# Transposing normalised rows by DMA in place of TensorE in a hybrid decoder block

## The chip, the cores and the metric

The kernel runs on all 8 cores of one Trainium2 chip; each core computes one of the 8 sequences, and the cores do not exchange data. A core has five engines with instruction streams of their own: PE (TensorE, matmuls), ACT (ScalarE), DVE (VectorE), POOL (GpSimd) and SP (SyncE, which here only issues DMAs). The metric is the device time of the slowest core, in microseconds (us).

## The reference

One decoder layer on x of shape (8, 4096, 1024). What is computed, cut to what matters:

```python
h = rms_norm(x, norm1_pre) * (1.0 + scale1) + shift1
z = h @ w_in                                   # 1024 -> 512 (u), 512 (v), 512 (pool)
y_a = spatial_gating(z[..., :1024], ...)       # gelu, layer norm of v, mix in chunks of 128
y_b = multiscale_pool(z[..., 1024:], ...)      # trailing means over 2, 4, 8, 16 tokens
mix = jnp.concatenate([y_a, y_b], axis=-1) @ w_out
x = x + gate1 * rms_norm(mix, norm1_post)
h = rms_norm(x, norm2_pre) * (1.0 + scale2) + shift2
f = jnp.square(jax.nn.relu(h @ w_fc1)) @ w_fc2 # 1024 -> 4096 -> 1024
x = x + gate2 * rms_norm(f, norm2_post)
```

shift, scale and gate come from a vector c per sequence: `silu(c) @ w_ada + b_ada`. So they are one value per channel for the whole of a core's work.

## The kernel before

**Tiles.** A core's 4096 tokens are 16 tiles of 256 (two halves s of 128 rows). At the start w_ada is streamed through ACT, DVE and PE to get shift, scale and gate (some 200 us), and w_in, w_out and fc1 are loaded into SBUF for good. fc2's weights do not fit: they pass through `fc2buf`, three slabs of 512 KB, 16 slabs per tile. In tile 0 POOL loads them as float32 and casts, and SP writes them to the DRAM tensor `fc2s`; later tiles read `fc2s` back.

**Two generators.** `mixer(i)` computes the first sub-layer of tile i and the second norm; `ffn(i)` the MLP. mixer(0) runs alone. Then the program text interleaves ffn(i) with mixer(i+1): each of 16 steps of ffn emits fc1(jp), fc2(jp-2) and the load of a later slab, and from the second step on one piece of the mixer follows. Every engine runs its instructions in that text's order; `Sched` adds semaphore waits from the reads and writes that each operation names. Nothing is reordered at run time.

**Where the rows are transposed.** A matmul contracts over partitions, so normalised rows (128 tokens on partitions, 1024 channels) must become channels on partitions. `norm_A` (L338) takes sums of squares on ACT and 1/rms on DVE, `norm_A2` (L345) scales x into the bf16 tile `hbf`, half 0 on ACT (L346), half 1 on DVE (L348). `norm_B` (L352) transposes 8 blocks of 128x128 for each half on PE into a PSUM bank (L359), and evicts them with one multiply and add per channel, half 0 on ACT (L368), half 1 on DVE (L377), into `hP` (two buffers, by the tile's parity). Each mixer calls norm_B twice:

- **in the middle** of the FFN beside it: after fc1(4), fc2(2) and a slab load; w_in's matmuls (L407, L450, L465) read `hP` one step later, after fc1(5) and fc2(3);
- **at the tile's end**: after fc1(15) and fc2(13); then only fc2(14) and fc2(15) stand before fc1(0) of the next tile, which reads this `hP`.

After fc2(15) ACT squares the four banks (L655), DVE multiplies them by the gate (L661), computes 1/rms and adds to x (L673), and SP stores the tile (L679). The load of the tile after next (L212, `x_load`, emitted before the mixer's piece in the fourth step) writes the buffer of the tile stored before, so it waits on SP for that store to land.

**SP's queue** carries, in the text's order: slab loads (each waits for the fc2 that frees its buffer), the store of the tile, the load of x.

Of the kernel before, what the change touches and what calls it, by code (L numbers as in the profile page):

```python
# [16 lines left out]
PE, ACT, DVE, POOL, SP = "pe", "act", "dve", "pool", "sp"  # L17
# [61 lines left out]
def build(NT=16):  # L79
    S = NT * T  # L80
    nc = bass.Bass("TRN2", target_bir_lowering=False)
    dt_in = lambda name, shape: nc.dram_tensor(name, shape, F32, kind="ExternalInput").ap()
# [4 lines left out]
    bspb_d = dt_in("bspb", [128, 512])  # L87
    mask_d = dt_in("mask", [128, 512])
    wspT_d = dt_in("wspT", [128, 512])
    ident_d = dt_in("ident", [128, 128])  # L90
    wpool_d = dt_in("wpool", [128, 512])
    bada_d = dt_in("bada", [1, 6144])
    wada_d = dt_in("wada", [128, 8 * 6144])
# [7 lines left out]
    sc = Sched()  # L101
# [3 lines left out]
    with contextlib.ExitStack() as _st:  # L105
# [3 lines left out]
        fc2buf = _st.enter_context(nc.sbuf_tensor("fc2buf", [128, 3, 2, 1024], BF16))  # L109
        wsp_sb = _st.enter_context(nc.sbuf_tensor("wsp_sb", [128, 4, 128], BF16))  # L110
        wpool_sb = _st.enter_context(nc.sbuf_tensor("wpool_sb", [128, 4, 128], BF16))
        ident = _st.enter_context(nc.sbuf_tensor("ident_sb", [128, 128], BF16))
        ones = _st.enter_context(nc.sbuf_tensor("ones_sb", [128, 128], F32))
        gp1 = _st.enter_context(nc.sbuf_tensor("gp1", [128, D], F32))
        gp2 = _st.enter_context(nc.sbuf_tensor("gp2", [128, D], F32))
# [19 lines left out]
        ps = _st.enter_context(nc.psum_tensor("ps", [128, 8, 512], F32))  # L135
        B = {}

        def buf(name):
            if name not in B:
                B[name] = Buf(name)  # L140
            return B[name]

        def bank(b):
            return ps[:, b, :]

        def bank_bf(b):
            return ps[:, b, :].bitcast(BF16)

        def Bps(b):
            return buf("ps%d" % b)  # L150
# [18 lines left out]
        def rstd_chain(src_ap, src_bufs, n, inv_d, tag):  # L169
# [7 lines left out]
            def chain():  # L177
# [24 lines left out]
               writes=[buf("Bt")])  # L202
        sc.dma(SP, lambda e: e.dma_start(out=vg[:, 0, :], in_=wspT_d[:, :]), "c_ws", writes=[buf("vg0")])
        sc.dma(SP, lambda e: e.dma_start(out=vg[:, 1, :], in_=mask_d[:, :]), "c_mk", writes=[buf("vg1")])
        sc.dma(POOL, lambda e: e.dma_start(out=ident[:], in_=ident_d[:, :]), "c_id", writes=[buf("ident")])
        sc.dma(POOL, lambda e: e.dma_start(out=wpool_sb[:].rearrange("p g d -> p (g d)"), in_=wpool_d[:, :]),
               "c_wp", writes=[buf("wpool")])
        def x_load(i):
# [6 lines left out]
        for hh in range(2):  # L215
            sc.dma(POOL, lambda e, hh=hh: e.dma_start(out=w_in_sb[:, hh * 4:(hh + 1) * 4, :],
                                                      in_=win_v[:, hh * 4:(hh + 1) * 4, :]),
# [4 lines left out]
              reads=[buf("cv")], writes=[buf("s_th")])  # L222
        sc.op(DVE, lambda e: e.tensor_scalar(out=sm[:, c_hf:c_hf + 8], in0=sm[:, c_th:c_th + 8], scalar1=1.0,
                                             scalar2=0.5, op0=ALU.add, op1=ALU.mult),
              reads=[buf("s_th")], writes=[buf("s_hf")])
        sc.op(DVE, lambda e: e.tensor_tensor(out=sm[:, c_sc:c_sc + 8], in0=sm[:, c_hf:c_hf + 8],
                                             in1=cv[:, C_C:C_C + 8], op=ALU.mult),
              reads=[buf("s_hf"), buf("cv")], writes=[buf("s_sc")])
# [4 lines left out]
        for b in range(24):  # L233
# [26 lines left out]
            def mm_mod(e, b=b, pr=pr, accv=accv):  # L260
# [31 lines left out]
        for q in range(4):  # L292
# [16 lines left out]
              reads=[buf("vg0"), buf("vg1")], writes=[buf("vg0")])  # L309
        sc.op(ACT, lambda e: e.activation(out=wsp_sb[:].rearrange("p h t -> p (h t)"), in_=vg[:, 0, :], func=AF.Identity),  # L310
              reads=[buf("vg0")], writes=[buf("wsp")])
        sc.op(PE, lambda e: e.matmul(ps[:, 1, :], lhsT=ones[:, :], rhs=vg[:, 0, :], start=True, stop=True),
              reads=[buf("vg0"), buf("ones")], writes=[Bps(1)])
# [21 lines left out]
        MB = (6, 7)  # L335
# [15 lines left out]

        def norm_B(dstT, dstT_buf, gcol, shcol):  # L352
            for s in range(2):
                mb = MB[s]

                def tr(e, s=s, mb=mb):
                    ins = None
                    for k in range(8):
                        ins = e.transpose(out=bank_bf(mb)[:, k * 128:(k + 1) * 128],  # L359
                                          in_=hbf[:, s, k * 128:(k + 1) * 128], identity=ident[:])  # L360
                    return ins
                sc.op(PE, tr, reads=[buf("hbf_%d" % s), buf("ident")], writes=[Bps(mb)])

                if s == 0:
                    def ev(e, s=s, mb=mb):
                        ins = None
                        for k in range(8):
                            ins = e.activation(out=dstT[:, k, s * 128:(s + 1) * 128],  # L368
                                               in_=bank_bf(mb)[:, k * 128:(k + 1) * 128], func=AF.Identity,
                                               scale=mc[:, gcol + k:gcol + k + 1], bias=mc[:, shcol + k:shcol + k + 1])  # L370
                        return ins
                    sc.op(ACT, ev, reads=[Bps(mb)] + MODB, writes=[buf(dstT_buf + "_%d" % s)])
                else:
                    def ev(e, s=s, mb=mb):
                        ins = None
                        for k in range(8):
                            ins = e.tensor_scalar(out=dstT[:, k, s * 128:(s + 1) * 128],  # L377
                                                  in0=bank_bf(mb)[:, k * 128:(k + 1) * 128],
                                                  scalar1=mc[:, gcol + k:gcol + k + 1],
                                                  scalar2=mc[:, shcol + k:shcol + k + 1], op0=ALU.mult, op1=ALU.add)  # L380
                        return ins
                    sc.op(DVE, ev, reads=[Bps(mb)] + MODB, writes=[buf(dstT_buf + "_%d" % s)])

        def mixer(i):
            slot = i % 3
# [6 lines left out]
            norm_A2(slot, r1, br1)  # L392
            yield
            norm_B(hT, "hP%d" % (i % 2), G1, SH1)
            yield
            if i > 0:
# [353 lines left out]
def _host_inputs(inputs, NT=16):  # L750
    f = lambda a: np.ascontiguousarray(np.asarray(a, dtype=np.float32))
    S = NT * T
    x = f(inputs["x"])
    c = f(inputs["c"])
    pmaj = lambda w: np.ascontiguousarray(f(w).reshape(8, 128, -1).transpose(1, 0, 2).reshape(128, -1))
    col = lambda v, n: np.ascontiguousarray(f(v).reshape(n, 128).T)
    rc = np.zeros((4, 16), np.float32)
    for g in range(4):
        w = 2 << g
        for t in range(16):  # L760
            rc[g, t] = 1.0 / min(t + 1, w)
    shared = {
        "n1pb": np.ascontiguousarray(np.broadcast_to(f(inputs["norm1_post"])[None, :], (128, D))),
        "n2pb": np.ascontiguousarray(np.broadcast_to(f(inputs["norm2_post"])[None, :], (128, D))),
        "bspb": np.ascontiguousarray(np.broadcast_to(f(inputs["b_spatial"]).reshape(1, 512), (128, 512))),
        "mask": np.ascontiguousarray(np.tile(np.triu(np.ones((128, 128), np.float32)), (1, 4))),
        "wspT": np.ascontiguousarray(f(inputs["w_spatial"]).transpose(2, 0, 1).reshape(128, 512)),
        "ident": np.eye(128, dtype=np.float32),
        "wpool": np.ascontiguousarray(f(inputs["w_pool"]).transpose(1, 0, 2).reshape(128, 512)),
        "bada": f(inputs["b_ada"]).reshape(1, 6144),  # L770
        "wada": np.ascontiguousarray(f(inputs["w_ada"]).reshape(8, 128, 24, 256).transpose(1, 2, 0, 3).reshape(128, -1)),
        "w_in": pmaj(inputs["w_in"]),
        "w_out": pmaj(inputs["w_out"]),
        "w_fc1": pmaj(inputs["w_fc1"]),
        "w_fc2": f(inputs["w_fc2"]),
    }
    in_maps = []
    for b in range(x.shape[0]):
        cvec = np.zeros((128, NCV), np.float32)
        cvec[:, C_C:C_C + 8] = col(c[b], 8)  # L780
        cvec[:, C_N1:C_N1 + 8] = col(inputs["norm1_pre"], 8)
        cvec[:, C_N2:C_N2 + 8] = col(inputs["norm2_pre"], 8)
        cvec[:, C_LG:C_LG + 4] = col(inputs["ln_v_gain"], 4)
        cvec[:, C_LB:C_LB + 4] = col(inputs["ln_v_bias"], 4)
        cvec[:, C_BP:C_BP + 4] = col(np.asarray(inputs["b_pool"]).reshape(-1), 4)
        cvec[:, C_PS:C_PS + 4] = col(inputs["pool_scale"], 4)
        cvec[:, C_RC:C_RC + 64] = rc.reshape(1, 64)
        m = dict(shared)
# [11 lines left out]
```

How the kernel before makes its waits and increments, by code:

```python
            def run(eng_name, eng):  # L715
                waited = {}
                for (deps, fn, key, amt) in sc.ops[eng_name]:
                    for (k_, v_) in deps:
                        if waited.get(k_, 0) >= v_:
                            continue
                        eng.wait_ge(sems[k_], v_)
                        waited[k_] = v_
                    if fn is None:
                        continue
                    ins = fn(eng)
                    ins.then_inc(sems[key], amt)
```

## Time and profile before

| | us |
|---|---|
| median of three runs | 1632.91 |
| range of the runs | 1631.17 to 1744.33 |
| profiled execution: span of the slowest core (4) | 1624.9 |
| profiled execution: spans of all cores | 1608.6 to 1624.9 |
| PE busy / DVE / ACT / POOL in the span | 1331.5 / 767.3 / 595.6 / 326.2 |

For the profiled execution the page gives the span, from the first to the last instruction of the core, and no other time. The mean granted TensorE clock of the cores lies between 0.953 and 0.965 of full speed. DMA moves 218.79 MB on this core. To read it: the page's sums cover a start of some 270 us (w_ada and mixer(0) alone) and 16 tiles of about 85 us, so what a change does in a tile is read from the timeline of one tile and multiplied.

### The profile page before, as it was taken

To read this page: it belongs to the slowest core of one execution; us is meant where nothing else is said; L and a number is where in the kernel's file an instruction comes from. 1 tells how busy PE (TensorE), PEld (TensorE's weight loads), DVE (VectorE), ACT (ScalarE), POOL (GpSimd) and SP (SyncE) were. 2 spreads that over 40 slices of the span, in tenths; PEclk is the share of its full clock that TensorE was granted. 3 is DMA by queue.
4 is the path that set the end of the run, shared out by engine and by line. 5 is a ranking of instruction groups with operands and counts; after the bars stand their busy time and mean duration, and the time that the engine had idled before them with its cause. 6 is when DMAs were issued, how large, how long until landed. Compare 5 with 4: busy or idle time off the path is not lost.

```text
span 1624.9 us, 27071 instructions; the slowest of 8 cores (1608.6 to 1624.9 us)
## 1 busy us (share of the span) xinstructions
PE 1331.5 (82%) x8674; PEld 855.0 (53%) x8818; DVE 767.3 (47%) x1993; ACT 595.6 (37%) x1315; POOL 326.2 (20%) x319
## 2 busy tenths in 40 slices
PE   0543345989898989898989898989899898999896
PEld 0211023647565656565656565656566565656564
DVE  0443344445555454554546364645454545464531
ACT  1544323334342524242525242434343342424231
POOL 0000001322222122221222122222122222122221
PEclk9999987999999999999999999999999999999998
DMA  8478823994342424242524233343433342433243
GB/s 205 181 201 196 225 51 79 207 188 145 104 146 94 156 92 169 78 169 78 182 74 150 102 121 127 104 156 104 156 103 138 107 140 99 157 100 135 91 157 117
DMA packets 88491, 218.79 MB, mean 135 GB/s; under 512 B 5768, under 2 KB 5920, under 8 KB 84384
## 3 DMA queue, kind: packets, MB, share of 16 engines
q1 hardware_dynamic: 82704, 194.87, 35.0%
q0 software_dynamic: 5648, 22.19, 8.7%
q8 instruction: 73, 1.20, 0.3%
q14 instruction: 66, 0.54, 0.1%
HBM read 214.05 MB, written 25.17 MB: 147 GB/s over the span
## 4 chain that ended last, share of the span: by engine, by line
PE 54%; DVE 23%; DMA 11%; issue 6%; ACT 3%; POOL 1%; DVEq 1%; SPq 1%; ACTq 0%; POOLq 0%
PE ps L635 18%; PE ps L616 15%; PE ps L548 7%; DMA fc2buf<-fc2s 5%; DMA xb<-wada 5%; DVE pt L426 4%; PE ps L407 4%; PE ps L450 3%; PE ps L465 3%; DVE xb L673 3%; DVE tmpS L509 2%; DVE sm L187 2%; DVE xb L253 1%; DVE tmp L661 1%; DVE vg L661 1%
## 5 line engine op out<-in xcount | busy, mean ns | idle before, releaser
L616 PE MATMUL ps<-hP,fc_sb 128*128 128x256 bf16 x4096 | 510.4, 281 | 7.2 <-ACT rl L620 4.4
L635 PE MATMUL ps<-fc2buf,hid 128*128 128x512 bf16 x1936 | 474.7, 385 | 29.3 <-DMA fc2buf<-fc2s 13.8
L616 PEld LDWEIGHTS ps<-hP,fc_sb 128*128 128x128 bf16 x4096 | 410.2, 101 | 103.1 <-issue 11.7
L622 POOL TENSOR_TENSOR hid<-rl 128x512 bf16<-128x512 f32 x256 | 272.7, 1067 | 936.2 <-ACT rl L620 872.4
L635 PEld LDWEIGHTS ps<-fc2buf,hid 128*128 128x128 bf16 x2048 | 201.5, 100 | 226.3 <-issue 42.0
L620 ACT ACTIVATE rl<-ps 128x512 f32<-128x512 f32 x256 | 152.1, 595 | 421.1 <-PE ps L616 413.6
L261 PE MATMUL ps<-rl,ones_sb 128*1 128x256 f32 x48 | 24.3, 609 | 114.7 <-DVE rl L257 112.7
L548 PE MATMUL ps<-w_out_sb,yT 128*128 128x512 bf16 x496 | 116.4, 383 | 2.3 <-DVE yT L534 1.4
L250 ACT ACTIVATE xb<-xb,sm 128x256 f32<-128x256 f32 x192 | 78.4, 493 | 106.8 <-DMA xb<-wada 106.8
L368 ACT ACTIVATE hP<-ps,mc 128x128 bf16<-128x128 bf16 x256 | 92.7, 467 | 29.8 <-PE ps L359 29.8
L377 DVE TENSOR_SCALAR hP<-ps,mc 128x128 bf16<-128x128 bf16 x256 | 67.5, 337 | 73.5 <-PE ps L359 73.5
L552 ACT ACTIVATE junk<-ps 128x512 bf16<-128x512 f32 x64 | 38.2, 597 | 147.6 <-PE ps L548 143.3
L548 PEld LDWEIGHTS ps<-w_out_sb,yT 128*128 128x128 bf16 x512 | 50.3, 99 | 63.4 <-issue 4.6
L558 DVE TENSOR_TENSOR tmp<-ps,gp 128x512 f32<-128x512 f32 x32 | 22.1, 692 | 126.0 <-ACT junk L552 126.0
L426 DVE TENSOR_TENSOR pt<-Z 128x271 f32<-128x271 f32 x64 | 28.2, 440 | 106.8 <-ACT Z L412 103.3
L346 ACT ACTIVATE hbf<-xb,sm 128x1024 bf16<-128x1024 f32 x32 | 36.7, 1148 | 96.1 <-DVE sm L190 96.1
L340 ACT ACTIVATE junk<-xb 128x1024 bf16<-128x1024 f32 x64 | 67.4, 1053 | 8.3 <-DVE xb L567 5.2
L525 PE MATMUL ps<-diff,wpool_sb 128*128 128x256 bf16 x64 | 14.6, 317 | 65.9 <-DVE tmpS L509 65.9
L261 PEld LDWEIGHTS ps<-rl,ones_sb 128*1 128x1 f32 x48 | 2.7, 80 | 120.4 <-issue 120.4
L514 POOL TENSOR_TENSOR yT<-tmpS,ubf 128x512 bf16<-128x512 f32 x32 | 36.9, 1152 | 139.2 <-DVE tmpS L509 139.2
L187 DVE SCALAR_TENSOR_TENSOR sm<-sm 128x2 f32<-128x2 f32 (+1 forms) x192 | 54.8, 285 | 20.7 <-DVE sm L185 0.3
L661 DVE TENSOR_TENSOR tmp<-ps,gp 128x512 f32<-128x512 f32 x32 | 22.1, 692 | 89.5 <-ACT junk L655 88.1
(80 smaller groups left out, 1238.3 us busy)
## 6 DMA issues: line engine op xcount, KB each, us to landing
fc2buf<-fc2s SPq DMA_DIRECT2D x240, 512.0 KB, 3.8
xb<-wada SPq DMA_DIRECT2D x24, 1024.0 KB, 7.7
xb<-x SPq DMA_DIRECT2D x16, 1024.0 KB, 6.1
out<-xb SPq DMA_DIRECT2D x16, 1024.0 KB, 5.0
fc_sb<-w_fc POOLq DMA_DIRECT2D x4, 2048.0 KB, 19.9
fc2buf<-w_fc POOLq DMA_DIRECT2D x16, 512.0 KB, 7.8
fc2s<-fc2buf SPq DMA_DIRECT2D x16, 512.0 KB, 6.3
w_in_sb<-w_in POOLq DMA_DIRECT2D x2, 1536.0 KB, 23.4
```

The lines of the kernel that those rows point to most:

```text
L187: sc.op(DVE, lambda e: e.scalar_tensor_tensor(out=u, in0=t, scalar=-0.5, in1=vv, op0=ALU.mult, op1=ALU.mult), reads=[bt_, bv], writes=[bu])
L250: ins = e.activation(out=stg[:, k, :], in_=stg[:, k, :], func=AF.Identity, scale=scv[:, k:k + 1])
L340: sc.op(ACT, lambda e, s=s: e.activation(out=junk[:], in_=xs(slot, s), func=AF.Square, accum_out=sm[:, ss_col + s:ss_col + s + 1]), reads= ...
L368: ins = e.activation(out=dstT[:, k, s * 128:(s + 1) * 128], in_=bank_bf(mb)[:, k * 128:(k + 1) * 128], func=AF.Identity, scale=mc[:, gcol ...
L377: ins = e.tensor_scalar(out=dstT[:, k, s * 128:(s + 1) * 128], in0=bank_bf(mb)[:, k * 128:(k + 1) * 128], scalar1=mc[:, gcol + k:gcol + k ...
L407: ins = e.matmul(ps[:, mb, gg * T:(gg + 1) * T], lhsT=w_in_sb[:, k, 1024 + g * 128:1024 + (g + 1) * 128], rhs=hT[:, k, :], start=(k == 0), ...
L426: sc.op(DVE, lambda e, src=src, dst=dst, lo=lo, sh=sh: e.tensor_tensor(out=dst[:, lo:272], in0=src[:, lo:272], in1=src[:, lo - sh:272 - sh ...
L548: ins = e.matmul(ps[:, mb, :], lhsT=yT[:, k, s * 128:(s + 1) * 128], rhs=w_out_sb[:, k, hf * 512:(hf + 1) * 512], start=(k == 0), stop=(k ...
L616: ins = e.matmul(ps[:, fb, jj * T:(jj + 1) * T], lhsT=fc1_sb[:, k, j * 128:(j + 1) * 128], rhs=h2T[:, k, :], start=(k == 0), stop=(k == 7))
L620: sc.op(ACT, lambda e: e.activation(out=rl[:, jp % 2, :], in_=ps[:, fb, :], func=AF.Relu), reads=[Bps(fb)], writes=[buf("rl%d" % (jp % 2))])
L622: sc.op(POOL, lambda e: e.tensor_tensor(out=hid[:, jp % 3, :], in0=rl[:, jp % 2, :], in1=rl[:, jp % 2, :], op=ALU.mult), reads=[buf("rl%d" ...
L635: ins = e.matmul(ps[:, 2 * s + hf, :], lhsT=hid[:, jp % 3, jj * T + s * 128:jj * T + (s + 1) * 128], rhs=fc2buf[:, sl, jj, hf * 512:(hf + ...
```

## The change

`norm_B` no longer uses PE, PSUM or ACT. For each half SP issues `dma_start_transpose`, which reads 128 x 1024 bf16 of `hbf` and writes the 8 transposed blocks into `hP` in SBUF. DVE then multiplies and adds in place in `hP`, 8 operations of 128x128, for both halves. The identity matrix and its load go.

```diff
         def norm_B(dstT, dstT_buf, gcol, shcol):
             for s in range(2):
-                mb = MB[s]
-
-                def tr(e, s=s, mb=mb):
+                sc.dma(SP, lambda e, s=s: e.dma_start_transpose(out=dstT[:, :, s * 128:(s + 1) * 128],
+                                                                in_=hbf[:, s, :]),
+                       "tr%d" % s, reads=[buf("hbf_%d" % s)], writes=[buf(dstT_buf + "_%d" % s)])
+
+                def ev(e, s=s):
                     ins = None
                     for k in range(8):
-                        ins = e.transpose(out=bank_bf(mb)[:, k * 128:(k + 1) * 128],
-                                          in_=hbf[:, s, k * 128:(k + 1) * 128], identity=ident[:])
-                    return ins
-                sc.op(PE, tr, reads=[buf("hbf_%d" % s), buf("ident")], writes=[Bps(mb)])
-
-                if s == 0:
...
-                    sc.op(ACT, ev, reads=[Bps(mb)] + MODB, writes=[buf(dstT_buf + "_%d" % s)])
-                else:
...
-                    sc.op(DVE, ev, reads=[Bps(mb)] + MODB, writes=[buf(dstT_buf + "_%d" % s)])
+                        ins = e.tensor_scalar(out=dstT[:, k, s * 128:(s + 1) * 128],
+                                              in0=dstT[:, k, s * 128:(s + 1) * 128],
+                                              scalar1=mc[:, gcol + k:gcol + k + 1],
+                                              scalar2=mc[:, shcol + k:shcol + k + 1], op0=ALU.mult, op1=ALU.add)
+                    return ins
+                sc.op(DVE, ev, reads=MODB, writes=[buf(dstT_buf + "_%d" % s)])
```

SP's queue over one tile before, from the store of one tile to that of the next (fc2buf<-fc2s are slab loads, xb<-x is the load of a tile):

```order
L679 DMA out<-xb 128x2x1024
L594 DMA fc2buf<-fc2s 128x2x1024 x2
L212 DMA xb<-x 128x2x1024
L594 DMA fc2buf<-fc2s 128x2x1024 x14
L679 DMA out<-xb 128x2x1024
```

and the same stretch of SP's queue in the changed kernel, whose line numbers are lower by 6 to 22:

```order
L657 DMA out<-xb 128x2x1024
L572 DMA fc2buf<-fc2s 128x2x1024 x2
L206 DMA xb<-x 128x2x1024
L572 DMA fc2buf<-fc2s 128x2x1024
L348 DMA_TRANSPOSE hP<-hbf 128x8x128 x2
L572 DMA fc2buf<-fc2s 128x2x1024 x11
L348 DMA_TRANSPOSE hP<-hbf 128x8x128 x2
L572 DMA fc2buf<-fc2s 128x2x1024 x2
L657 DMA out<-xb 128x2x1024
```

The transposes of the middle stand behind the store, the load of x and three slabs; those of the tile's end behind the slab of their own step.

PE before, from fc2(13) of one tile (L616 is fc1, L635 fc2, L359 the transposes, L407 w_in's first part) to w_in of the next mixer:

```order
L635 MATMUL ps<-fc2buf,hid 128x512 x8
L359 MATMUL ps<-ident_sb,hbf 128x128 x16
L635 MATMUL ps<-fc2buf,hid 128x512 x16
L616 MATMUL ps<-hP,fc_sb 128x256 x48
L635 MATMUL ps<-fc2buf,hid 128x512 x8
...
L359 MATMUL ps<-ident_sb,hbf 128x128 x16
L616 MATMUL ps<-hP,fc_sb 128x256 x16
L635 MATMUL ps<-fc2buf,hid 128x512 x8
L407 MATMUL ps<-hP,w_in_sb 128x256 x32
```

and in the changed kernel, where fc1 is L594, fc2 L613 and w_in L385:

```order
L594 MATMUL ps<-hP,fc_sb 128x256 x16
L613 MATMUL ps<-fc2buf,hid 128x512 x24
L594 MATMUL ps<-hP,fc_sb 128x256 x48
L613 MATMUL ps<-fc2buf,hid 128x512 x8
...
L594 MATMUL ps<-hP,fc_sb 128x256 x16
L613 MATMUL ps<-fc2buf,hid 128x512 x8
L385 MATMUL ps<-hP,w_in_sb 128x256 x32
```

Only the two groups of transposes are gone; the order of all other matmuls stays.

## Rows read from the trace of the kernel before

**Rows 1.** The page, busy time and share of the span, slowest core.
```profile
PE 1331.5 (82%) x8674; PEld 855.0 (53%) x8818; DVE 767.3 (47%) x1993; ACT 595.6 (37%) x1315; POOL 326.2 (20%) x319
```

**Rows 2.** PE's timeline, one middle tile: start, duration, instructions, [idle before <-releaser].
```profile
867.90 1.06 PE L359 MATMUL ps<-ident_sb,hbf 128*128 128x128 bf16 x16
868.79 3.62 PE L635 MATMUL ps<-fc2buf,hid 128*128 128x512 bf16 x16
872.24 3.66 PE L616 MATMUL ps<-hP,fc_sb 128*128 128x256 bf16 x32
...
888.06 1.05 PE L359 MATMUL ps<-ident_sb,hbf 128*128 128x128 bf16 x16 [1.18 <-ACT hbf L346]
888.95 1.91 PE L616 MATMUL ps<-hP,fc_sb 128*128 128x256 bf16 x16
891.38 1.89 PE L635 MATMUL ps<-fc2buf,hid 128*128 128x512 bf16 x8 [0.52 <-DMA fc2buf<-fc2s]
893.11 3.66 PE L407 MATMUL ps<-hP,w_in_sb 128*128 128x256 bf16 x32
```

**Rows 3.** PE's timeline, the last tile, which has no mixer beside it.
```profile
1551.76 3.66 PE L616 MATMUL ps<-hP,fc_sb 128*128 128x256 bf16 x32
...
1570.86 1.89 PE L635 MATMUL ps<-fc2buf,hid 128*128 128x512 bf16 x8 [2.62 <-DMA fc2buf<-fc2s]
```

**Rows 4.** Timeline of all engines, the same middle tile, DVE's lines.
```profile
869.06 2.11 DVE L377 TENSOR_SCALAR hP<-ps,mc 128x128 bf16<-128x128 bf16 x8 [2.74 <-PE ps L359]
...
873.35 1.47 DVE L661 TENSOR_TENSOR tmp<-ps,gp 128x512 f32<-128x512 f32 x2 [2.18 <-ACT junk L655]
...
882.52 2.19 DVE L673 SCALAR_TENSOR_TENSOR xb<-vg,sm,xb 128x512 f32<-128x512 f32 x2
```

**Rows 5.** SP's timeline, the same tile: issues of DMAs and the time they hold SP.
```profile
868.15 0.36 SPq L594 DMA_DIRECT2D fc2buf<-fc2s  x1
...
884.80 0.38 SPq L679 DMA_DIRECT2D out<-xb  x1
...
889.86 0.37 SPq L212 DMA_DIRECT2D xb<-x  x1
890.39 0.37 SPq L594 DMA_DIRECT2D fc2buf<-fc2s  x1
```

**Rows 6.** Windows: stretch, length, busy PE, PEld, DVE, ACT, POOL, clock, DMA share, GB/s.
```profile
890.00:892.00 2.00, 1.48 (x11) 0.84 (x10) 1.44 (x7) 2.00 (x6) 0.00 (x0) 1.00 1.08 414
```

**Rows 7.** The page, DMA queue: packets, MB, share of 16 engines' time.
```profile
q1 hardware_dynamic: 82704, 194.87, 35.0%
```

**Rows 8.** DMA issues from 867 to 869 us: KB, us to landing.
```profile
fc2buf<-fc2s SPq DMA_DIRECT2D x1, 512.0 KB, 3.5
```

**Rows 9.** DMA issues of the whole span, the shortest load.
```profile
cv<-cvec SPq DMA_DIRECT2D x1, 52.0 KB, 2.3
```

**Rows 10.** Groups by form, DVE: busy us, mean ns of one, idle before.
```profile
L397 DVE COPY Z<-Z 128x64 f32<-128x64 f32 x15 | 2.8, 188 | 0.0
```

**Rows 11.** DMA issues from 889.8 to 890.9 us: KB, us to landing.
```profile
xb<-x SPq DMA_DIRECT2D x1, 1024.0 KB, 6.1
fc2buf<-fc2s SPq DMA_DIRECT2D x1, 512.0 KB, 7.4
```

**Rows 12.** PE's timeline after waits at the pooling matmuls, and a window there.
```profile
837.15 0.59 PE L525 MATMUL ps<-diff,wpool_sb 128*128 128x256 bf16 x2 [2.15 <-DVE tmpS L509]
837.52 3.62 PE L616 MATMUL ps<-hP,fc_sb 128*128 128x256 bf16 x16
...
843.62 3.62 PE L548 MATMUL ps<-w_out_sb,yT 128*128 128x512 bf16 x16
...
837.50:841.30 3.80, 3.65 (x18) 2.57 (x17) 1.34 (x3) 0.00 (x0) 1.80 (x2) 0.50 0.02 4
```

**Rows 13.** PE's timeline in mixer(0), which runs alone.
```profile
211.55 1.87 PE L359 MATMUL ps<-ident_sb,hbf 128*128 128x128 bf16 x16 [4.77 <-ACT hbf L346]
216.02 6.38 PE L407 MATMUL ps<-hP,w_in_sb 128*128 128x256 bf16 x32 [2.60 <-DVE hP L377]
```

More of the change, by code:

```diff
@@ L89, in build @@
     wspT_d = dt_in("wspT", [128, 512])
-    ident_d = dt_in("ident", [128, 128])
     wpool_d = dt_in("wpool", [128, 512])
@@ L111, in build @@
         wpool_sb = _st.enter_context(nc.sbuf_tensor("wpool_sb", [128, 4, 128], BF16))
-        ident = _st.enter_context(nc.sbuf_tensor("ident_sb", [128, 128], BF16))
         ones = _st.enter_context(nc.sbuf_tensor("ones_sb", [128, 128], F32))
@@ L144, in bank @@
             return ps[:, b, :]
-        def bank_bf(b):
-            return ps[:, b, :].bitcast(BF16)
         def Bps(b):
@@ L204, in build @@
         sc.dma(SP, lambda e: e.dma_start(out=vg[:, 1, :], in_=mask_d[:, :]), "c_mk", writes=[buf("vg1")])
-        sc.dma(POOL, lambda e: e.dma_start(out=ident[:], in_=ident_d[:, :]), "c_id", writes=[buf("ident")])
         sc.dma(POOL, lambda e: e.dma_start(out=wpool_sb[:].rearrange("p g d -> p (g d)"), in_=wpool_d[:, :]),
@@ L362, in norm_B @@
-                sc.op(PE, tr, reads=[buf("hbf_%d" % s), buf("ident")], writes=[Bps(mb)])
-                if s == 0:
[L365 to L370, printed above, removed]
-                        return ins
-                    sc.op(ACT, ev, reads=[Bps(mb)] + MODB, writes=[buf(dstT_buf + "_%d" % s)])
-                else:
[L374 to L381, printed above, removed]
-                    sc.op(DVE, ev, reads=[Bps(mb)] + MODB, writes=[buf(dstT_buf + "_%d" % s)])
@@ L767, in _host_inputs @@
         "wspT": np.ascontiguousarray(f(inputs["w_spatial"]).transpose(2, 0, 1).reshape(128, 512)),
-        "ident": np.eye(128, dtype=np.float32),
         "wpool": np.ascontiguousarray(f(inputs["w_pool"]).transpose(1, 0, 2).reshape(128, 512)),
```

## Prediction

> **What bounds the kernel now.** I read the page first (which engine is busy), then the PE timeline of one tile in the middle (what PE does and where it stands idle), then the timelines of the other engines and of SP's queue at the two places where rows are transposed, and last the landing times of the transfers around them.
>
> PE is the busiest engine [rows 1]. In the PE timeline a tile takes about 85 us and PE hardly pauses; two places matter. **The tile's end:** the 16 transposes stand between fc2(13) and fc2(14) and cost from 867.90 to 868.79, 0.89 us; fc1(0) of the next tile starts at 872.24, which I call P0 [rows 2]. **The middle:** the 16 transposes wait 1.18 us for the normalised rows, start at 888.06, and w_in's first matmuls start at 893.11 = P0 + 20.87 [rows 2]. Between them fc2(3) starts at 891.38 = P0 + 19.1, after a wait for its slab. The last tile has no mixer and no transposes in the middle, and there fc2(3) waits 2.62 us for that slab and starts at 1570.86, again 19.1 after fc1(0) at 1551.76 [rows 2, 3]. So the slab, not the transposes, sets the middle: taking them off PE there gives nothing while the slab comes no earlier. It comes late because SP issues it behind the store of the finished tile, at 884.80, when DVE has ended L673, whose last pair starts at 882.52 and takes 2.19 [rows 4, 5].
>
> **The change, part by part.** PE loses 2 x 16 transposes per mixer, ACT its 8 evictions for half 0, DVE its 8 for half 1. DVE gains 16 in-place operations, and SP's queue two transposing DMAs of 256 KB per norm. The consumer now waits for DVE, DVE for the DMA, and the DMA for whatever stands ahead of it on SP and on the DMA engines.
>
> *Price of one transposing DMA.* No row shows one. From below: 256 KB at the 414 GB/s that the engines reach at 890 to 892 [rows 6], 0.63 us. From above: in runs of 256 bytes (128 bf16 values) it is 1,024 packets, 64 for each of 16 engines; a packet of queue q1 takes 0.350 x 16 x 1624.9 / 82,704 = 0.11 us [rows 7], so 7 us. I take 1.2 us, twice the plain copy, because moved bytes are the nearest thing in the rows and only the write side comes in short runs. Landing by itself lies between 2.3 us (52 KB) and 3.5 us (512 KB) after issue [rows 8, 9]. The Trainium skill ("Advanced Engine Details and Errata", X-Bar Transpose) holds transposing DMAs to be as fast as ordinary ones; by that the 1.2 would be 0.63 and the forecast some 34 us less.
>
> *Price of DVE's 8 operations on one half.* From PSUM the 8 take 2.11 us [rows 4]; SBUF to SBUF a 128x64 copy takes 188 ns, 1.5 us for 8 [rows 10]. I take 1.6, between 0.8 (half the copy's) and 2.1. Half 0 is scaled while half 1 is in flight, so one half counts.
>
> *Tile's end.* SP issues the slab of the step at 868.15 and it lands 3.5 us later [rows 5, 8]. The two transposes follow it in the same queue, issued at about 868.7. The rows are there: PE began its transposes at 867.90 without a wait [rows 2]. I let them follow the slab's data: 871.65 + 2 x 1.2 = 874.05, + 1.6 for DVE = 875.65. Without transposes PE would be done with fc2(15) at 872.24 - 0.89 = 871.35 and stand idle 4.3 us. P0 moves from 872.24 to 875.65, **+3.4 us**. Queued behind the waiting DVE are the gate multiplications L661, which started at 873.35 [rows 4], 1.11 after P0; now they start right at P0, so the store of the tile goes out at P0 + 11.4 in place of 884.80 - 872.24 = 12.56.
>
> *The middle.* On SP the transposes stand behind the store, two slabs, the load of x and one more slab. The load of x waits for the store to land and is issued at 889.86, 5.06 after it; the slab behind it is issued at 890.39 and, on engines that are full, lands 7.4 us later [rows 5, 6, 11], 13.0 after the store's issue. With the store at P0 + 11.4 that is P0 + 24.4, + 2.4 for two transposes + 1.6 for DVE = P0 + 28.4 for w_in, against P0 + 20.87: **+7.5 us**. PE could be there at P0 + 19.7 (slab 1.2 earlier, then 1.73 of fc2), so it stands idle nearly 9 us. Behind PE's wait the rest of the mixer moves as a whole.
>
> *The clock.* After an idle stretch cut only by two pooling matmuls (the last wait 2.15 us) the granted clock is 0.50, the 1.2 GHz level, and fc1 and fc2 take from 837.52 to 843.62, 6.1 us [rows 12]; the same step takes 893.11 - 888.95 - 0.52 of wait, 3.6, at full clock, 2.4 GHz [rows 2]: 2.5 lost. I count **+2.5** after the middle's wait. At the tile's end I count nothing though the clock may fall there too: slower steps between P0 and w_in only shorten the wait for DVE, store, load and transpose, which don't depend on PE. If that cover is gone it costs 2.5 more.
>
> *Covered:* ACT's saved 8 evictions (nothing waits for them last), POOL, later slabs (issued behind the transposes, needed three steps on). *Start:* two norms on an idle path; from the first transposes to w_in 211.55 to 216.02, 4.5 us [rows 13]; now landing 2.3 to 3.5, + 1.2 + 1.6, about 5.5: **+1 us each**.
>
> *Sum:* (3.4 + 7.5 + 2.5) x 15 mixers beside an FFN + 2 = **+203 us**. The profiled span is 1624.9; the page gives no other time for that execution, and its span stands 8.0 us under the median of 1632.91. 1624.9 + 203 + 8 = **1836 us**. With both prices at their ends (0.63 to 2; 0.8 to 2.1 for DVE) and the clock's 2.5 in or out, a mixer costs 7.1 to 17.6 us: 1742 to 1900.
>
> **Rivals.**
> *The transfers ahead don't hold the transposes back.* In favour: at the tile's end the engines have room. Against: the slab behind the load of x takes 7.4 us where one alone takes 3.5. Then half 1 lands 3.4 us after half 0's issue, + 1.6: end 873.7 (+1.5), middle, issued at P0 + 11.4 + 5.06 + 0.53 + 0.4 = 17.4, + 5.0 = P0 + 22.4 (+1.6); waits under 3 us, clock perhaps kept. 3.1 x 15 + 2 = 48, 1681; with the clock lost 1719.
> *Transposes run at packet pace,* 7 us each. In favour: 256-byte rows, the upper bound above. Against: nothing but the rate of plain copies. End: 871.65 + 14 + 1.6 = 887.3, +15; middle P0 + 24.4 + 14 + 1.6 = 40, +19; with 2.5, 36.5 x 15, and 14 for each norm at the start: 1633 + 548 + 28 = 2209. The Trainium skill's VectorE page ("VectorE: DVE Perf Modes", The three transpose paths) speaks against the change in this way: 1309 ns for a 128x128 block by DMA against 390 by TensorE. Eight blocks one after another would be 10.5 us a transfer, and the time by this sum an estimated 2,430.
> *Not slower:* the transposes land under PE's other work. The place is the tile's end and the point is 871.35 less 0.8 for DVE: half 1 must land within 1.9 us of issue (in the middle 1.5). Then a mixer saves 0.89 and the store's earlier 1.2: 2.1 x 15 = 31, 1602. Up to about 3.7 us of landing the loss stays under 2%, if nothing ahead holds them. Against: the smallest timed load took 2.3, and both DMA and DVE are added to a place where PE had 3.5 us of cover.
>
> **How the numbers follow.** The forecast has 0.68, the first rival 0.14, packet pace 0.10, not slower 0.08. 2% (33 us) is about what a measurement of this kernel can tell. Faster by over 2% would need more than the 31 us to be had: 0.02. Within 2%: the rest of the last rival and a corner of the first, 0.08. Slower: 0.90. The range from 1680 to 1925 holds the forecast's cases and the first rival, and leaves out 0.18.
>
> **What would show it.** No PE or ACT instruction in norm_B; PE waiting for DVE's hP before w_in by 7 to 10 us and before fc1(0) by 3 to 5 us, 15 times each; the transposes in the middle landing some 9 us after issue, those at the end some 5; granted clock at half after the middle's wait; the store 11.4 after fc1(0). It is wrong if the transposes land in under 4 us in the middle, if a transpose by itself takes much more than 2 us, or if SP is held so long by one that the slabs come late.

## Result and profile after

The changed kernel takes 1838.14 us (1836.90 to 1850.59, four runs) against 1632.04; the ratio is 1.130, 95% interval 1.125 to 1.135. The forecast was 1836. The profiled execution's span is 1837.1 us on its slowest core, 212 more than before; this core (3) is read below. In some runs of the kernel before and of most kernels further on, cores of one die ran at a lower clock: the ratios leave out the runs that this clearly lengthened, and the traces of e2, e5 and e6 are read on a core of the other die (1, 1 and 5).

The page first, PE's line, the group of the new DVE operations and the new transfers (x64, median us to landing):

```profile
PE 1364.7 (74%) x8306; PEld 854.0 (46%) x8306; DVE 807.8 (44%) x2249; ACT 508.0 (28%) x1059; POOL 330.4 (18%) x318
...
L355 DVE TENSOR_SCALAR hP<-hP,mc 128x128 bf16<-128x128 bf16 x512 | 117.1, 308 | 284.7 <-DMA hP<-hbf 284.7
...
hP<-hbf SPq DMA_TRANSPOSE x64, 4.5
```

Beside [rows 1], PE has the 512 transposes less (its weight loads, one for each, fall from 8818 to 8306; some matmul records are missing in rows 1) and yet the span is longer: PE's share fell from 82% to 74%. DVE stands idle 284.7 us for the DMA. PE's waits (what waited, for whom, us in total, times, longest) show the two places:

```profile
PE ps L385 <- DVE Z L375: 126.1, 15, 19.6
...
PE ps L594 <- DVE hP L355: 105.2, 16, 19.8
...
PE ps L385 <- DVE hP L355: 14.6, 1, 14.6
```

L385 is w_in, L594 fc1. "Z L375" is a copy that DVE does right behind the scaling, so PE's wait on DVE's counter is put down to it.

One tile, PE (start, duration, [idle before]), which answers to [rows 2]:

```profile
975.09 5.34 PE L613 MATMUL ps<-fc2buf,hid 128*128 128x512 bf16 x24
985.87 8.29 PE L594 MATMUL ps<-hP,fc_sb 128*128 128x256 bf16 x48 [5.44 <-DVE hP L355]
...
1002.66 1.91 PE L594 MATMUL ps<-hP,fc_sb 128*128 128x256 bf16 x16
1004.41 1.89 PE L613 MATMUL ps<-fc2buf,hid 128*128 128x512 bf16 x8
1012.59 5.16 PE L385 MATMUL ps<-hP,w_in_sb 128*128 128x256 bf16 x32 [6.29 <-DVE Z L375]
1017.58 1.91 PE L594 MATMUL ps<-hP,fc_sb 128*128 128x256 bf16 x16
```

P0 is 985.87. PE waits 5.44 us there and 6.29 in the middle, and w_in starts at P0 + 26.7 (before: P0 + 20.87 [rows 2]). DVE and SP in the same tile, which answer to [rows 4, 5]:

```profile
981.96 3.66 DVE L355 TENSOR_SCALAR hP<-hP,mc 128x128 bf16<-128x128 bf16 x16 [6.71 <-DMA hP<-hbf]
985.53 1.28 DVE L639 TENSOR_TENSOR tmp<-ps,gp 128x512 f32<-128x512 f32 x2
...
1008.78 3.66 DVE L355 TENSOR_SCALAR hP<-hP,mc 128x128 bf16<-128x128 bf16 x16 [8.55 <-DMA hP<-hbf]
```

```profile
977.57 3.16 SPq L348 DMA_TRANSPOSE hP<-hbf  x2
...
994.97 0.38 SPq L657 DMA_DIRECT2D out<-xb  x1
...
999.90 0.41 SPq L206 DMA_DIRECT2D xb<-x  x1
1002.91 0.36 SPq L572 DMA_DIRECT2D fc2buf<-fc2s  x1
1003.37 4.16 SPq L348 DMA_TRANSPOSE hP<-hbf  x2
```

At the end the pair is issued at 977.57, DVE starts when half 0 has landed 4.4 us later, finds half 1 landed as well, and works 3.66 us without a gap. In the middle the pair is issued at P0 + 17.5, DVE starts 5.4 us later. A pair holds SP for 3.2 to 4.2 us, where a plain issue holds it 0.4.

In the middle this tile is one of the quick ones. Over the last 14 tiles of the trace the middle's pair holds SP 5.4 us in the mean, DVE starts 6.7 us after its issue, and w_in 10.5 us after it (8.5 to 12.2; 9.2 here), at P0 + 27.3; in the kernel before the mean is P0 + 21.2. The tile's end hardly varies: fc1(0) starts 8.4 us after the pair's issue.

### The profile page after: what moved, and what is told of

Its sections match the earlier page's. It is cut to its first block, busy times and chain, and to the rows that moved or that the text cites. A ratio compares the mean times of both kernels' runs of the same rounds, so it can differ in the third digit from the quotient of the medians.

```text
span 1837.1 us, 26348 instructions; the slowest of 8 cores (1821.1 to 1837.1 us)
## 1 busy us (share of the span) xinstructions
PE 1364.7 (74%) x8306; PEld 854.0 (46%) x8306; DVE 807.8 (44%) x2249; ACT 508.0 (28%) x1059; POOL 330.4 (18%) x318
## 4 chain that ended last, share of the span: by engine, by line
PE 55%; DVE 19%; DMA 15%; issue 4%; ACT 3%; POOL 1%; SPq 1%; DVEq 1%; ACTq 0%; POOLq 0%
PE ps L594 20%; PE ps L613 16%; DMA hP<-hbf 8%; PE ps L526 6%; DVE hP L355 5%; PE ps L385 5%; DMA xb<-wada 4%; DVE pt L404 3%; PE ps L428 3%; PE ps L443 3%; DVE tmpS L487 2%; DMA fc2buf<-w_fc 1%; DVE xb L247 1%; ACT junk L633 1%; DMA out<-xb 1%
## 5 line engine op out<-in xcount | busy, mean ns | idle before, releaser
L594 PE MATMUL ps<-hP,fc_sb 128*128 128x256 bf16 x4096 | 537.0, 291 | 105.2 <-DVE hP L355 105.2
L594 PEld LDWEIGHTS ps<-hP,fc_sb 128*128 128x128 bf16 x4096 | 424.5, 104 | 220.5 <-issue 113.2
L613 PE MATMUL ps<-fc2buf,hid 128*128 128x512 bf16 x2048 | 485.0, 382 | 5.9 <-DMA fc2buf<-w_fc 5.8
L600 POOL TENSOR_TENSOR hid<-rl 128x512 bf16<-128x512 f32 x256 | 277.3, 1083 | 1133.2 <-ACT rl L598 1133.2
L613 PEld LDWEIGHTS ps<-fc2buf,hid 128*128 128x128 bf16 x2048 | 202.2, 99 | 205.9 <-issue 14.8
L355 DVE TENSOR_SCALAR hP<-hP,mc 128x128 bf16<-128x128 bf16 x512 | 117.1, 308 | 284.7 <-DMA hP<-hbf 284.7
L385 PE MATMUL ps<-hP,w_in_sb 128*128 128x256 bf16 x512 | 93.0, 367 | 140.7 <-DVE Z L375 126.1
L385 PEld LDWEIGHTS ps<-hP,w_in_sb 128*128 128x128 bf16 x512 | 65.7, 130 | 172.5 <-issue 149.2
L390 ACT ACTIVATE Z<-ps 128x512 f32<-128x512 f32 x32 | 19.1, 597 | 236.2 <-PE ps L385 236.2
L536 DVE TENSOR_TENSOR tmp<-ps,gp 128x512 f32<-128x512 f32 x32 | 22.1, 692 | 120.5 <-ACT junk L530 120.5
L180 DVE TENSOR_TENSOR sm<-sm 128x2 f32<-128x2 f32 (+1 forms) x192 | 53.4, 278 | 20.7 <-DVE sm L185 0.8
```

The lines of the kernel that those rows point to most:

```text
L385: ins = e.matmul(ps[:, mb, gg * T:(gg + 1) * T], lhsT=w_in_sb[:, k, 1024 + g * 128:1024 + (g + 1) * 128], rhs=hT[:, k, :], start=(k == 0), ...
L594: ins = e.matmul(ps[:, fb, jj * T:(jj + 1) * T], lhsT=fc1_sb[:, k, j * 128:(j + 1) * 128], rhs=h2T[:, k, :], start=(k == 0), stop=(k == 7))
L600: sc.op(POOL, lambda e: e.tensor_tensor(out=hid[:, jp % 3, :], in0=rl[:, jp % 2, :], in1=rl[:, jp % 2, :], op=ALU.mult), reads=[buf("rl%d" ...
L613: ins = e.matmul(ps[:, 2 * s + hf, :], lhsT=hid[:, jp % 3, jj * T + s * 128:jj * T + (s + 1) * 128], rhs=fc2buf[:, sl, jj, hf * 512:(hf + ...
```

## Experiments

All against the kernel before, measured beside them (1627.8 to 1629.6). Means of tiles are over the last 14 of a trace.

**e1_end_only, e2_mid_only, e3_start_only: one place at a time by DMA.** The edit keeps both versions of norm_B and chooses by place:

```diff
-            norm_B(hT, "hP%d" % (i % 2), G1, SH1)
+            (norm_B_dma if MID else norm_B)(hT, "hP%d" % (i % 2), G1, SH1)
...
-            norm_B(hT, "hP%d" % (i % 2), G2, SH2)
+            (norm_B_dma if END else norm_B)(hT, "hP%d" % (i % 2), G2, SH2)
```

e1: MID never, END for i > 0. e2: MID for i > 0, END never. e3: both for i == 0.

> Only the norm at the tile's end goes by DMA (15 times); the middle norm and both norms of mixer(0) stay on PE. Theory (queue, transfer and DVE in series, nothing to cover them): fc1(0) waits 5.4 us for DVE's hP as in the changed kernel, less the 0.89 of PE transposes, and the clock's loss at the tile's start (8.3 us for three fc1 in place of 5.5) is no longer hidden behind a wait in the middle but partly covered by the slab: +5.3 a tile, 80 us, 1712. Rival (the end is nearly covered, the middle carries the loss): under 25 us, below 1660. My sum on record gave +3.4 a tile, 1683.

> Only the norm in the middle goes by DMA (15 times); the end and mixer(0) stay on PE. Theory: the chain store, load of x, slab, transposes, DVE starts from a store at P0 + 12.5, not at P0 + 9.1, so w_in comes at about P0 + 30: +9.5, and 1 for the clock; 15 x 10.4 + 8 more in tile 0 = 164, 1796. So end alone, middle alone and start alone add up to about 255, more than the 206 of all together, because the wait at the end lets DVE finish the old tile sooner. Rival (the parts are independent and add up): 206 - 80 - 11 = 115, 1747.

> Only the two norms of mixer(0) go by DMA. Theory from the changed kernel's trace (fc1(0) of tile 0 starts 10.7 us later): +10.7, 1643. My sum on record: +2, 1634. Rival (the later start is swallowed by the waits of tile 0, whose slabs come through POOL's queue): 0, 1632.

Measured: e1 1689.1, +61 (one run); e2 1798.6, ratio 1.107 (1.103 to 1.111), +171; e3 1.0056 (1.003 to 1.008), +9, near the 10.7 expected and not the record's 2. Together 241, more than the 206 of all at once: the parts do not add up, and the end adds little once the middle is by DMA. From w_in of one mixer to that of the next, the mean of the last 14 intervals: before 85.5, e1 89.6, e2 95.7, changed kernel 98.1. The mechanism shows in e2, whose PE and SP timelines read:

```profile
1050.13 3.66 PE L632 MATMUL ps<-hP,fc_sb 128*128 128x256 bf16 x32
...
1069.35 1.89 PE L651 MATMUL ps<-fc2buf,hid 128*128 128x512 bf16 x8 [2.82 <-DMA fc2buf<-fc2s]
1079.95 6.00 PE L423 MATMUL ps<-hP,w_in_sb 128*128 128x256 bf16 x32 [8.72 <-DVE Z L413]
```

```profile
1062.69 0.38 SPq L695 DMA_DIRECT2D out<-xb  x1
...
1068.65 6.31 SPq L386 DMA_TRANSPOSE hP<-hbf  x2
```

Here P0 is 1050.13. Without a wait at the end the store leaves at P0 + 12.56, not at P0 + 9.1; the load of x, issued behind its landing, and the slab are still moving when the transposes are issued at P0 + 18.52, the pair holds SP 6.3 us, and w_in starts at P0 + 29.8, as expected. The wait for the slab at fc2(3) has grown to 2.82; the prediction had read 2.62 from the last tile [rows 3]. In e1 the middle is untouched: fc1(0) at 992.59 waits 5.48, and w_in follows at P0 + 20.98:

```profile
992.59 8.10 PE L632 MATMUL ps<-hP,fc_sb 128*128 128x256 bf16 x48 [5.48 <-DVE hP L393]
...
1009.20 1.06 PE L359 MATMUL ps<-ident_sb,hbf 128*128 128x128 bf16 x16
...
1013.57 3.66 PE L423 MATMUL ps<-hP,w_in_sb 128*128 128x256 bf16 x32
```

The slower fc1 (8.1 us in place of 5.5) only fills the waits for slab and rows that stood there before, so the expected 5.3 a tile was too much; 1689 lies nearer to the record's own 1683.

**e4_no_norm_b: no transposing at all.**

```diff
-            norm_B(hT, "hP%d" % (i % 2), G1, SH1)
+            if i < 2:
+                norm_B(hT, "hP%d" % (i % 2), G1, SH1)
...
-            norm_B(hT, "hP%d" % (i % 2), G2, SH2)
+            if i == 0:
+                norm_B(hT, "hP%d" % (i % 2), G2, SH2)
```

> The kernel before with transposes and evictions of the normalised rows left out from tile 1 on (14 in the middle, 15 at the end): the matmuls read what tiles 0 and 1 left in hP. It bounds what any way of transposing could save. Theory (the middle is set by the slab, not by the transposes): 0.9 to 2.1 a tile, 14 to 31 us, 1601 to 1618. Rival (PE time and waits of the transposes count in full, 3.1 to 3.6 a tile): 46 to 54 us, 1578 to 1586.

Measured: 1634.1, ratio 1.0055 (1.003 to 1.008). Not even the expected 0.9 a tile. PE's waits, and one tile:

```profile
PE ps L637 <- DMA fc2buf<-fc2s: 44.2, 16, 4.2
```

```profile
961.48 3.66 PE L618 MATMUL ps<-hP,fc_sb 128*128 128x256 bf16 x32
...
980.51 1.89 PE L637 MATMUL ps<-fc2buf,hid 128*128 128x512 bf16 x8 [2.64 <-DMA fc2buf<-fc2s]
982.23 3.66 PE L408 MATMUL ps<-hP,w_in_sb 128*128 128x256 bf16 x32
```

What the transposes free in the middle is waited for at fc2(3) again: it starts at P0 + 19.4 in the mean, before at P0 + 19.5. In the tile above w_in then starts at P0 + 20.75, before at P0 + 20.87 [rows 2]. But that is so in 3 of the last 14 tiles only. In the other 11 fc2(3) itself runs slower, behind waits of 2.6 to 4.2 us, and w_in starts at P0 + 21.8 to 23.9, as in the tile before the one shown (then a window there, clock third from the end); why the clock holds in 3 tiles is not shown:

```profile
895.37 3.57 PE L637 MATMUL ps<-fc2buf,hid 128*128 128x512 bf16 x8 [4.17 <-DMA fc2buf<-fc2s]
898.73 4.62 PE L408 MATMUL ps<-hP,w_in_sb 128*128 128x256 bf16 x32
...
895.40:898.70 3.30, 3.30 (x8) 1.14 (x9) 0.00 (x0) 0.00 (x0) 0.00 (x0) 0.50 0.96 380
```

So the middle's transposes were covered by the slab; the 0.89 us at the tile's end were not, and went to the lower clock: w_in starts at P0 + 22.3 in the mean, before at P0 + 21.2.

**e5_no_scale: the changed kernel without DVE's part.**

```diff
-                sc.op(DVE, ev, reads=MODB, writes=[buf(dstT_buf + "_%d" % s)])
```

> The changed kernel without DVE's 16 operations per norm: scale and shift are left out, PE reads what the DMA wrote. Theory (DVE starts when half 0 has landed, half 1 lands before DVE is through half 0, so about 1.4 of DVE's 3.66 us are hidden): w_in and fc1(0) wait for the second landing, 2.2 to 2.4 us earlier at each of the two places: 15 x 4.6 = 69, 1769. Rival 1 (one half counts, 1.6 us, as in the sum on record): 48, 1790. Rival 2 (all of DVE's time is on the path at both places): 110, 1728.

Measured: ratio 1.074 (1.063 to 1.086) against 1.130, some 90 us less (100 by the fastest run of each, 1736.80 and 1836.90); between the theory's 69 and rival 2's 110, the record's one half refuted. From the pair's issue to fc1(0), SP and PE:

```profile
927.34 3.03 SPq L348 DMA_TRANSPOSE hP<-hbf  x2
...
932.71 5.40 PE L585 MATMUL ps<-hP,fc_sb 128*128 128x256 bf16 x48 [2.84 <-DMA hP<-hbf]
```

5.37 us here, 985.87 - 977.57 = 8.30 in the changed kernel: DVE is worth 2.9 us at the end (2.7 in the mean), not 1.6. In the middle w_in starts 2.3 us sooner after the issue in the mean, and the issue itself comes 1.5 us sooner after P0.

**e6_x_later: fewer bytes ahead of the transposes.**

```diff
-                if step == 4 and i + 2 < NT:
-                    x_load(i + 2)
...
+                if step == 6 and i + 2 < NT:
+                    x_load(i + 2)
```

and x_load(1) goes behind mixer(0).

> The changed kernel with the load of x issued two steps later, behind the transposes of the middle, and the load for tile 1 behind mixer(0). Theory from the changed kernel's trace (the slab ahead waits for fc2(2) and not for the store any more, so only the load's bytes are gone from in front): transposes land 1 us sooner, 15 us, 1823. Rival (the sum on record: the load of x is what holds them, since the slab behind it took 7.4 us in place of 3.5): 3.9 x 13 = 50, 1788. In mixer(0) the transposes land in 3 to 4 us if the load of x was ahead of them, and still in 5 to 6 if POOL's weight loads are what fills the engines.

Measured: 1.111 (1.107 to 1.115), 31 us less than the changed kernel, twice the theory and less than the rival. On core 5 the pair of the middle is issued at 988.60 and w_in starts at 996.79, 8.2 us later, against 9.2 in the changed kernel:

```profile
988.60 3.14 SPq L348 DMA_TRANSPOSE hP<-hbf  x2
...
996.79 3.57 PE L385 MATMUL ps<-hP,w_in_sb 128*128 128x256 bf16 x16 [5.27 <-DVE Z L375]
```

That would be the theory's 1 us, but the changed kernel's tile is a quick one. In the mean the stretch is 8.5 us here and 10.5 there, and w_in starts at P0 + 25.8 and P0 + 27.3; the load of x, moving in front, costs 2 us from issue to w_in, and the intervals differ by about as much (96.4 and 98.1). In mixer(0) the pair is issued at 212.68 and w_in starts at 221.80, 9.1 us later, against 223.16 - 213.17 = 10.0: the load of x accounts for 0.9 us there at most, which leaves POOL's weight loads for the rest, argued and not tried.

**e7_act_queue: the transposes on ACT's queue.**

```diff
-                sc.dma(SP, lambda e, s=s: e.dma_start_transpose(...
+                sc.dma(ACT, lambda e, s=s: e.dma_start_transpose(...
```

> The changed kernel with the transposing DMAs issued by ACT, on its own queue, in place of SP. Theory (they wait in SP's line and behind the bytes of slab and load): in the middle issued 1.4 us sooner, behind fc1(4)'s eviction, and landed 1 us faster; 2.4 to 4 a tile, 36 to 60 us, 1778 to 1802. Rival 1 (landing time is the transfer's own, whatever the queue): only the 1.4, 21 us, 1817, and landing stays at 4 to 5 us. Rival 2 (they hold ACT 1.2 to 2 us each, and the relu behind them comes late): slower than 1838.

Measured: 1.1435 (1.138 to 1.149), 22 us slower than on SP. ACT issues the middle's pair at 1008.99, before SP issues the slab of that step; and yet (the second row is fc1's relu, behind the pair on ACT):

```profile
1008.99 5.88 ACTq L348 DMA_TRANSPOSE hP<-hbf  x2
1015.03 0.60 ACT L598 ACTIVATE rl<-ps 128x512 f32<-128x512 f32 x1 [5.63 <-issue]
...
1020.84 1.88 DVE L355 TENSOR_SCALAR hP<-hP,mc 128x128 bf16<-128x128 bf16 x8 [12.36 <-DMA hP<-hbf]
1024.77 1.88 DVE L355 TENSOR_SCALAR hP<-hP,mc 128x128 bf16<-128x128 bf16 x8 [2.06 <-DMA hP<-hbf]
```

Half 0 lands nearly 12 us after issue (9.8 in the mean, on SP 6.7). At the tile's end it lands sooner than on SP, 3.4 us after issue in place of 4.5 in the mean, but half 1 comes later, and fc1(0) starts 9.2 us after issue in place of 8.4. So a place of its own in line does not bring the rows sooner. Rival 2 had the direction right and the reason not: the relu waits 5.63 us, but its result is needed only behind w_in, which waits longer for the rows. That the queues share the 16 engines fits the window then and was not tried by itself. The window (clock, DMA share and GB/s last) and the transposes' own queue on the page:

```profile
1018.00:1021.00 3.00, 0.00 (x0) 0.00 (x0) 0.16 (x1) 0.00 (x0) 0.00 (x0) 0.50 1.26 143
```

```profile
q10 hardware_dynamic: 67584, 16.79, 7.4%
```

The engines are full and move 143 GB/s, where plain transfers moved 414 [rows 6]. 67,584 packets for 64 transfers are 1,056 each, so about 256 bytes a packet, and 0.074 x 16 x 1860.9 / 64 = 34 us of engine time, 2.15 us on 16 engines. That is the mean price of a transfer, most of them beside others. Its price alone stands in the same trace, at the second norm of mixer(0), where from 270 to 280 us hardly anything else moves (queue; the pair's median us to landing):

```profile
q10 hardware_dynamic: 2112, 0.52, 27.5%
...
hP<-hbf ACTq DMA_TRANSPOSE x2, 3.1
```

0.275 x 10 / 2 = 1.4 us of all 16 engines for each, 190 GB/s.

**e8_store_later: the bound in the middle taken away, transposes on PE.**

```diff
-            ev = sc.dma(SP, lambda e: e.dma_start(out=dst, in_=srcv), "xs%d" % slot, reads=XB)
-            stores.append(ev)
+            if i + 1 == NT:
+                x_store(i)
...
+                if step == 4 and i > 0:
+                    x_store(i - 1)
                 if step == 4 and i + 2 < NT:
                     x_load(i + 2)
```

> The kernel before, with the store of a tile moved in SP's queue behind the next two slab loads; transposes stay on PE. In e4, without transposes, PE waited 2.6 to 4.2 us for the slab at fc2(3) and gained nothing. Theory (the slab behind the store is what sets the middle): fc2(3) no longer waits (0.52 a tile), w_in comes 0.5 to 0.7 sooner, 7 to 10 us, 1620 (0.994); PE's transposes there are now on the path with their 0.89 and their wait for the rows of 1.2 us. Rival (the store's place does not matter): 1.000.

Measured: 0.9865 (0.982 to 0.991), 22 us faster than before, where 7 to 10 were expected. fc2(3) no longer waits; PE's wait for the rows stays as it was (1.18 [rows 2]):

```profile
881.18 1.05 PE L359 MATMUL ps<-ident_sb,hbf 128*128 128x128 bf16 x16 [1.17 <-ACT hbf L346]
882.07 1.91 PE L616 MATMUL ps<-hP,fc_sb 128*128 128x256 bf16 x16
883.82 1.89 PE L635 MATMUL ps<-fc2buf,hid 128*128 128x512 bf16 x8
```

The expectation took the 0.52 us of one tile. Over all tiles PE in the kernel before waited for that slab (us in total, times, longest):

```profile
PE ps L635 <- DMA fc2buf<-fc2s: 13.8, 14, 2.6
```

**e10_no_norm_store_later: e8 and e4 together.**

> e8 (store behind the next two slab loads) with transposes and evictions left out from tile 1 on, as in e4. Theory (PE's transposes and their wait cost nothing in the kernel before only because the slab is later still; with the slab early they are on the path): against e8 it saves 0.89 at the end and 0.89 + 1.17 in the middle, 2.95 a tile, 44 us, about 1563. Rival (something else stands behind them, as in e4): about e8, 1607. In both this bounds what any transpose by DMA could save, and it is well below the 8 to 9 us that issue, landing and DVE take at each place.

Measured: 1560.4 and 1562.1, 45 us under e8 by the profiles' spans (1605.7 to 1560.5). With the slab early, the transposes on PE are worth 3 us a tile; with the slab late leaving them out gained nothing (e4). The same instructions are free or not by what else is late. One tile, where w_in starts at P0 + 17.95 (e8: P0 + 20.2 in the mean):

```profile
927.46 3.66 PE L618 MATMUL ps<-hP,fc_sb 128*128 128x256 bf16 x32
...
945.41 3.66 PE L408 MATMUL ps<-hP,w_in_sb 128*128 128x256 bf16 x32
```

**e11_spare_store_later: a version that beats both.** e8, and one `yield` moved in the mixer:

```diff
             yield
+            yield
             for gp_ in range(2):
                 mb = MB[gp_]
 
                 def mm_p(e, gp_=gp_, mb=mb):
...
                 yield
-            yield
             norm_A(slot, c_ss2, "ss2", ch2, r2, br2)
```

> e8, and the mixer's empty step, which stands ahead of the second norm, moved to between the spatial matmuls and the pooling matmuls; transposes on PE. Theory: the pooling matmuls no longer wait 1.64 + 2.15 us for DVE and the clock keeps its upper level, 4.6 us a tile saved; the second norm's rows then come about 2.3 us too late for the transposes at the tile's end; net 2.3 x 15 = 35 us, about 1572 (0.965 of before). Rival (DVE is what sets the mixer, so the wait only moves to the end): about e8, 1607.

Measured: 1558.97, ratio 0.956 (0.951 to 0.960), 70 us faster than before and 13 faster than expected. The pooling matmuls' wait is 0.48 in place of 1.64 + 2.15, the clock stays up (granted 1.00 from 890 to 900 us), and the wait for rows at the tile's end is 1.81:

```profile
890.75 0.38 PE L526 MATMUL ps<-diff,wpool_sb 128*128 128x256 bf16 x2 [0.48 <-DVE tmpS L509]
...
917.65 1.05 PE L359 MATMUL ps<-ident_sb,hbf 128*128 128x128 bf16 x16 [1.81 <-ACT hbf L346]
```

## Why the prediction was right, and where only the sum was

**The bound** was right and is shown for the middle: a late slab covered the transposes' time on PE there (e4, e8, e10). The 0.89 us at the tile's end were not covered, but left out they came back as lower clock (e4). So the change had nothing to save, and issue, landing and scaling, 8.4 us at the end and 10.5 in the middle in the mean, had 3.5 us of cover. The count of 15 mixers held.

**The size** came out to 2 us by terms that erred both ways: that it is so near is luck. A mixer costs 98.14 - 85.48 = 12.7 us on average, and 96.4 - 85.1 = 11.3 in the tile shown; the record had 13.4. In the mean the end adds 4.8 (3.4 on record), the middle 6.1 (7.5) and the clock behind it 1.6 (2.5). The record also added the 8 us between span and median; in the changed kernel they are 1 us apart.

- *Tile's end:* +3.4 on record; 5.44 of wait less 0.89 of transposes = +4.55. The step that failed is DVE's: "half 0 is scaled while half 1 is in flight, so one half counts". Half 1 was there before DVE was through half 0; an operation takes 229 ns from start to start, so SBUF in place of PSUM (264 [rows 4]) hardly shortens it, and e5 puts DVE at 2.9 us. The landing came out right by other parts: both halves 5.37 us after issue in e5, 5.35 on record (874.05 - 868.7). The record let the pair wait 2.95 us for the slab's data; but in the second norm of mixer(0), with no slab ahead, DVE starts 3.25 us after issue (274.39 to 277.64) and here 4.4, so by this comparison the slab held it about 1.2 us, and the rest is the pair's own landing.
- *Middle:* +7.5 on record; +5.85, 6.1 in the mean. The chain named there was not the one that ran. The store was issued at P0 + 9.1 (11.4 on record), the load of x at P0 + 14.0, and the slab ahead of the transposes waited for fc2(2), which came late behind three fc1 at the lower clock (8.29 us; granted 0.50 from 985.9 to 991, 1.2 GHz). The issue at P0 + 17.5 met the record's 17.4 for another reason. From there to w_in it took 9.2 us (10.5 in the mean), on record 28.4 - 17.4 = 11.0. In e2, with no wait at the end, the record's chain does run: from the store's issue to w_in it takes 29.8 - 12.56 = 17.3 us, on record 13.0 + 2.4 + 1.6 = 17.0.
- *Waiting in line* (the forecast's picture against the first rival): half right. Bytes on the move delay the transposes (e6: 10.5 to 8.5 us from issue to w_in; e2: DVE starts 7.8 us after issue in the mean, at the changed kernel's middle 6.7), but a queue of their own did not bring the rows sooner (e7). The first rival, both halves landing unhindered in 3.4 us, did not occur at either place.
- *Price of a transfer:* 1.2 us on record; 1.4 of full engine time alone and 2.15 in the mean of e7. The choice, twice a plain copy, was near for a transfer alone; what other traffic adds had no term. The packet count of the upper bound was right (1,056 against 1,024), its 0.11 us a packet was not: 2.15 x 16 / 1,056 = 0.033, and alone 0.021. So the rule of the Trainium skill that these transfers are as fast as ordinary ones ("Advanced Engine Details and Errata", X-Bar Transpose) is not borne out here, where a transfer alone moved at 190 GB/s and plain ones at 414 [rows 6]. Nor is the estimate of 10.5 us, eight times the 1309 ns of the Trainium skill ("VectorE: DVE Perf Modes", The three transpose paths).
- *Clock:* +2.5 on record after the middle. w_in's 32 matmuls took 1017.58 - 1012.59 = 5.0 in place of 3.5, so 1.5 (1.9 in the tile before, 2.1 in the mean), and the step behind the pooling matmuls lost less than before: 4.9 us to the next part of the mixer in place of 6.1 [rows 12], 1.2 back (0.5 in the mean).

```profile
1043.58 3.30 PE L594 MATMUL ps<-hP,fc_sb 128*128 128x256 bf16 x16
1046.72 1.89 PE L613 MATMUL ps<-fc2buf,hid 128*128 128x512 bf16 x8
1048.45 3.62 PE L526 MATMUL ps<-w_out_sb,yT 128*128 128x512 bf16 x16
```

The lower level itself is there as forecast, 0.50 while PE waits (window, clock third from the end) and still 0.50 under w_in from 1012.6 to 1015.0:

```profile
1010.00:1012.00 2.00, 0.00 (x0) 0.00 (x0) 2.00 (x10) 0.00 (x0) 0.00 (x0) 0.50 0.29 112
```

- *Start and tile 0:* +2 on record. Idle is PE there, not DMA. In mixer(0) w_in starts 10.0 us after the pair's issue, before 4.5 after the first PE transpose [rows 13]: +5.5 for the first norm; e3 puts both at +9. In tile 0 the transposes stand on SP behind the writing of fc2s, which waits for POOL's slab: PE waits 19.63 us, and the first interval takes 97.6 in place of 76.0. The prediction had put every tile at one price.

On the two cores profiled the first w_in comes 7 us later, the first interval takes 22 more, the other 14 take 177 more (188 on record) and what follows the last w_in 6 more, 212 in all.

## What to carry to other kernels

Before an operation is moved off the busy engine, ask what ends last at that place: here a slab behind a store did, leaving the work out altogether gained nothing (e4), and moving one store gained 1.3% (e8). An operation that goes from one engine to a chain of queue, transfer and second engine needs cover for the whole chain, 8 to 12 us here, and two such places in one loop do not add up, since a wait at one lets the rest catch up at the other. Size a transfer by what it takes alone and by what else moves at that moment: the same 256 KB took 1.4 us alone and 2.15 in company, and at the plain transfers' rate would have taken 0.63. And read more than one tile: the one shown here cost 11.3 us, the mean 12.7, and in e4 and e6 a single quick tile would have hidden the lower clock and half of the gain.

## What the runs showed of the hardware

A transposing DMA of 128 x 1024 bf16 moves in packets of about 256 bytes and took 1.4 us of all 16 engines alone, 2.15 in the mean of e7 (q10); alone it landed 3.1 us after issue, in the changed kernel 4.5 in the median, on a queue of its own 5.8 in the median and up to 12 in the middle's tile shown. In the changed kernel a pair held SP 2.6 to 7.1 us, and in e7 ACT's relu waited behind it. In-place multiply and add on 128x128 bf16 in SBUF ran at 229 ns an operation (3.66 us for 16), against 264 from PSUM [rows 4]. Eight matmuls of 128x512 took 898.73 - 895.37 = 3.36 us at a granted clock of 0.50 and 982.23 - 980.51 = 1.72 at 1.00 (e4).
